# Memory keys and values from unsplit weights, and six convolution taps at other places

### What is the reference?

```python
z = x @ w_in + b_in                                  # 320 tokens, 1024 channels
u = z_a[..., :D_A] * jax.nn.sigmoid(z_a[..., D_A:])  # branch A, D_A = 512
c_a = causal_depthwise_conv(u_full, w_conv_a, b_conv_a)      # 31 taps
y_a = silu(layer_norm(c_a)) @ w_a_out
...
kv = mem_prompt @ w_mem_kv[l]                        # 256 memory tokens, float32
mk, mv = kv[..., :512], kv[..., 512:]                # 4 heads of 128
s = einsum('bthd,bmhd->bhtm', q, mk) * 128 ** -0.5
o = einsum('bhtm,bmhd->bthd', softmax(s), mv)
```

### Which lines change?

The keys and values are computed by `product` from the unsplit weights in the ring and the unsplit memory, so the weights of `k` and `v` are no longer cast and subtracted, and the memory has no low part. A slot of the ring with a `k` or `v` unit is free for the next load once TensorE has used it, where before it was free once VectorE had split it; the memory's slots are free after ScalarE's copy. VectorE does two taps instead of one after `k` 1 and 3 and `v` 1 and 3, none after `zg` 0 and 5, and none are left over at the end. A counter that pads VectorE's program gets one increment more per tile in the dense feed-forward.

```diff
+TAPS_AT = {("k", 1): 2, ("k", 3): 2, ("v", 1): 2, ("v", 3): 2, ("zg", 0): 0, ("zg", 5): 0}
...
-            p.step([(l, "k", n)], (l, "k", n), split=True)
+            p.step([(l, "k", n)], (l, "k", n))
...
-            p.step([(l, "v", m) for m in range(2)] if c == 3 else [], (l, "v", c), split=True)
+            p.step([(l, "v", m) for m in range(2)] if c == 3 else [], (l, "v", c))
...
                 elif u - SLOTS in mem_units:
-                    sp.wait_ge(meml_ready, mem_units.index(u - SLOTS) + 1)
+                    sp.wait_ge(mem_ready, mem_units.index(u - SLOTS) + 1)
...
-                            act.copy(memh[:, 4 * m:4 * m + 4].rearrange("p a b -> p (a b)"), ring[:, u % SLOTS, :])\
-                                .then_inc(memh_ready, 1)
+                            act.copy(mem[:, 4 * m:4 * m + 4].rearrange("p a b -> p (a b)"), ring[:, u % SLOTS, :])\
+                                .then_inc(mem_ready, 1)
...
-                    if j == 3:
-
-                        for n, u in enumerate(mem_units[2 * l:2 * l + 2]):
-                            dve.wait_ge(memh_ready, 2 * l + n + 1)
-                            dve.tensor_tensor(meml[:, 4 * n:4 * n + 4].rearrange("p a b -> p (a b)"),
-                                              ring[:, u % SLOTS, :],
-                                              memh[:, 4 * n:4 * n + 4].rearrange("p a b -> p (a b)").bitcast(F32),
-                                              ALU.subtract).then_inc(meml_ready, 1)
...
-                    tap(taps.pop(0))
-                for k in taps:
-                    tap(k)
+                    for _ in range(TAPS_AT.get(key[1:], 1)):
+                        tap(taps.pop(0))
+                assert not taps
...
                         if f:
                             hidden_lo(f - 1)
+                            dve.sem_inc(dve_placed, 1)
...
-                pe.wait_ge(meml_ready, 2 * (l + 1))
+                pe.wait_ge(mem_ready, 2 * (l + 1))
                 for n in range(H_C):
-                    blocks((l, "k", n), memh, meml, N_MEM)
+                    w = weights(pe, l, "k", n)
+                    take(pe, l, "k", n)
+                    for k in range(KT):
+                        ins = product(bank(l, "k", n)[:, 0:N_MEM], w[:, P * k:P * k + P], mem[:, k], k, KT)
+                    step(ins)
                 for c in range(4):
-                    h, low = parts(pe, l, "v", c)
+                    w = weights(pe, l, "v", c)
                     for m in range(2):
                         if c == 0:
                             take(pe, l, "v", m)
                         for k in (2 * c, 2 * c + 1):
-                            out, cs = bank(l, "v", m), slice(512 * (k % 2), 512 * (k % 2) + 512)
-                            ms = slice(P * m, P * m + P)
-                            pe.matmul(out, memh[:, k, ms], h[:, cs], start=(k == 0), stop=False)
-                            pe.matmul(out, memh[:, k, ms], low[:, cs], start=False, stop=False)
-                            ins = pe.matmul(out, meml[:, k, ms], h[:, cs], start=False, stop=(k == KT - 1))
+                            ins = product(bank(l, "v", m), mem[:, k, P * m:P * m + P],
+                                          w[:, 512 * (k % 2):512 * (k % 2) + 512], k, KT)
                     step(ins)
```

More of the change, by code:

```diff
@@ L405, in trunk @@
         ua, ig, ig_flat = blocks_of(v, JA, LEN_A), blocks_of(v, JB, T), v
-        v, meml = share(JB * T, ("meml", KT, N_MEM))
+        v = cut(JB * T)
         pT, aa = blocks_of(v, 5, 2 * N_MEM), blocks_of(v, JB, T)
         v, oTh = share(JC * T, ("oTh", JC, T))
-        v, memh, hgh = share(JB * T, ("memh", KT, N_MEM), ("hgh", JB, T))
-        rr = blocks_of(v, JB, T)
+        v, hgh = share(JB * T, ("hgh", JB, T))
+        rr, mem = blocks_of(v, JB, T), blocks_of(v, KT, N_MEM)
         gg_flat = cut(JB * T)
@@ L490, in trunk @@
         xt_in = [sem("xt_in0"), sem("xt_in1")]
-        memh_ready, meml_ready = sem("memh_ready"), sem("meml_ready")
+        mem_ready = sem("mem_ready")
         xtl_ready, xn_ready, xn_half = sem("xtl_ready"), sem("xn_ready"), sem("xn_half")
@@ L1039, in _ @@
                 act.wait_ge(spl_ready, 1)
-                act.wait_ge(meml_ready, 2 * (l + 1))
                 for n in range(JB):
```

### What does the profiler show before the change?

The page is one execution under the profiler, slowest core; times in us unless marked ns, Lnnn a source line. Parts: engine busy times, 40 slices in busy tenths (PEclk is TensorE's granted clock), DMA queues, the critical chain, the costliest instruction groups (busy, mean ns, idle before and its releaser), DMA issues.

```text
span 1918.6 us, 30252 instructions
## 1 busy us (share of the span) xinstructions
PE 1806.6 (94%) x11495; PEld 1564.9 (82%) x11496; DVE 1454.7 (76%) x2067; ACT 1050.2 (55%) x1191; POOL 132.1 (7%) x159
## 2 busy tenths in 40 slices
PE   7998999899999999899979999999999999999993
PEld 7887899799987989789957777878787888888782
DVE  6998686665535899868576667888888888886766
ACT  4453654534334535374354566677777676765553
POOL 1110000000000111000012001020202020100000
PEclk9999999999999999999989999999999999999997
DMA  7564344344443554534336669999999999996763
GB/s 265 201 227 180 110 143 145 111 175 154 144 143 114 192 202 167 188 134 142 132 137 254 270 250 390 360 354 357 348 355 351 362 347 376 331 384 218 277 241 90
DMA packets 119393, 447.10 MB, mean 233 GB/s; under 512 B 11056, under 2 KB 11184, under 8 KB 118784
## 3 DMA queue, kind: packets, MB, share of 16 engines
q1 hardware_dynamic: 112288, 424.45, 59.9%
q0 software_dynamic: 7008, 21.34, 3.5%
HBM read 435.68 MB, written 12.67 MB: 234 GB/s over the span
## 4 chain that ended last, share of the span: by engine, by line
PE 39%; issue 4%; DVE 3%; ACT 2%; DMA 2%; SPq 0%; POOLq 0%; DVEq 0%; ACTq 0%; POOL 0%
PE psum L2053 11%; PE psum L2054 11%; PE psum L2055 11%; PE psum L2077 2%; ACT wph L639 2%; DMA e_ring<-experts 1%; DVE wpl L645 1%; PE psum L1767 1%; PE psum L2109 1%; PE psum L2118 1%; DVE hT L1711 0%; DMA out_acc<-arena,rows_out 0%; DVE stats L1201 0%; DVE arena L1704 0%; DMA x<-out_acc 0%
## 5 line engine op out<-in xcount | busy, mean ns | idle before, releaser
L645 DVE TENSOR_TENSOR wpl<-e_ring,wph 128x2048 fp32r<-128x2048 f32 x269 | 607.3, 2291 | 95.0 <-ACT wph L639 93.8
L639 ACT CAST wph<-e_ring 128x2048 fp32r<-128x2048 f32 x269 | 502.3, 1904 | 136.9 <-DMA e_ring<-experts 68.9
L589 DVE TENSOR_TENSOR wl<-ring,wh 128x1024 fp32r<-128x1024 f32 x234 | 285.3, 1224 | 202.6 <-ACT wh L583 201.8
L1781 PE MATMUL psum<-xTh,wh 128*128 128x320 f32 x1184 | 377.4, 319 | 38.7 <-DVE wl L589 22.8
L1782 PE MATMUL psum<-xTl,wh 128*128 128x320 f32 x1184 | 371.8, 314 | 0.0
L1783 PE MATMUL psum<-xTh,wl 128*128 128x320 f32 x1184 | 371.6, 314 | 0.0
L583 ACT CAST wh<-ring 128x1024 fp32r<-128x1024 f32 x234 | 243.5, 1046 | 156.6 <-PE psum L1802 71.2
L2053 PE MATMUL psum<-wph,xe 128*128 128x512 f32 (+1 forms) x768 | 296.3, 386 | 9.2 <-issue 5.3
L2054 PE MATMUL psum<-wph,xe 128*128 128x512 f32 (+1 forms) x768 | 291.0, 379 | 0.0
L2055 PE MATMUL psum<-wpl,xe 128*128 128x512 f32 (+1 forms) x768 | 289.6, 377 | 0.0
L1781 PEld LDWEIGHTS psum<-xTh,wh 128*128 128x128 f32 x1184 | 227.8, 192 | 51.5 <-DVE wl L589 32.1
(11 more groups left out here) (323 smaller groups left out, 2260.9 us busy)
## 6 DMA issues: line engine op xcount, KB each, us to landing
e_ring<-experts SPq DMA_DIRECT2D x264, 1024.0 KB, 6.0
ring<-stream SPq DMA_DIRECT2D x274, 512.0 KB, 3.2
lnp<-rows POOLq DMA_DIRECT2D x4, 1024.0 KB, 6.0
x<-x POOLq DMA_DIRECT2D x3, 512.0 KB, 5.6
arena<-x0T SPq DMA_DIRECT2D x2, 640.0 KB, 5.9
o_a<-arena POOLq DMA_DIRECT2D x2, 540.0 KB, 8.1
o_k<-arena POOLq DMA_DIRECT2D x2, 512.0 KB, 6.4
o_v<-arena POOLq DMA_DIRECT2D x2, 512.0 KB, 8.4
```

Source lines behind the costliest of these rows:

```text
L589: dve.tensor_tensor(wl[:, q % SPLITS, :], ring[:, u % SLOTS, :], wh[:, q % SPLITS, :].bitcast(F32), ALU.subtract).then_inc(lo_done, 1)
L639: act.copy(wph[:, SLOT_OF[m % NPOS], :], ring_place(m).rearrange("p u c -> p (u c)")).then_inc(hi_e, 1)
L645: dve.tensor_tensor(wpl[:, s, :], ring_place(m).rearrange("p u c -> p (u c)"), wph[:, s, :].bitcast(F32), ALU.subtract).then_inc(lo_e, 1)
L1781: pe.matmul(out, h[:, k], hi[:, k], start=(k == 0), stop=False)
```

### How fast was the old version?

| what | value |
|---|---|
| time, median of 3 runs (range) | 1917.83 us (1915.32 to 1918.96) |
| profiled execution: its own time | 1920.39 us |
| profiled execution: span of the trace | 1918.6 us |
| TensorE matmul busy | 1806.6 us, 94%, granted clock 0.978 |
| VectorE busy | 1454.7 us, 76% |
| ScalarE busy | 1050.2 us, 55% |
| DMA | 447.10 MB, mean 233 GB/s |

### What did the forecast say?

TensorE was taken as never resting, with VectorE setting its pace in places. Waits -17.1 us, less 1 that stays, plus 10 to 13 of added work, minus about 1.5 at the values: some 6 us won, 1911.5 us, range 1904 to 1921.

### What happened to the run time?

Change in run time: +0.42%.

| | before | after |
|---|---|---|
| time, median of 6 runs each (range) | 1917.09 us (1915.32 to 1918.96) | 1925.38 us (1922.34 to 1927.78) |
| profiled execution: its own time, span | 1920.39 us, 1918.6 us | 1924.36 us, 1922.6 us |
| TensorE matmul busy | 1806.6 us | 1813.1 us |
| VectorE busy | 1454.7 us | 1432.9 us |
| ScalarE busy | 1050.2 us | 1034.9 us |

The ratio is 1.0042 with a 95% interval of 1.0032 to 1.0053: the change made the kernel slower by 8.3 us, although VectorE, which TensorE was waiting for, has 22 us less to do. The two profiled executions lie 4 us apart, not 8, so the traces show about half of the difference.

A forecast was written before the change was run, and what follows sets the result against it.

The forecast's parts named there:

- Nearly all of the 17.1 us of waits goes: TensorE's waits before projections whose low weights are not made yet, 17.1 us, nearly all go; 1 us stays.
- VectorE will be ahead when the gates begin: At the attention's gates, the run of five taps shrinks to two, about 7 us sooner, so VectorE should be ahead.
- The four extra taps fill the freed time: In the key and value stretch, four extra taps fill VectorE time freed by dropped splits, some 11 us per layer.
- 10 to 13 us more TensorE work, all on the path: Exact key and value products: 0.8 us more per key unit, at most that per value unit, sixteen units over two layers.
- The way to the other side: Waits are late weights, returning behind scalar cast or load; added work nearly alone, about 1928 us; chance of slower 0.14.

### Why was the prediction wrong?

The forecast was 1911.5 us, 6 us faster; the kernel measured 8.3 us slower (1925.38 against 1917.09 us).

**The main cause.** The lead that VectorE wins at the gates of the attention is thrown away there, and what TensorE loses before the gates is passed on whole. The split of the third gate unit needs weights whose load waits until TensorE has used the cached values, and VectorE's program has 15 us of short convolutions behind that split and the fifth gate unit's split behind those. So the fifth gate unit starts 23.5 us after the cached values' product before the change and 23.7 us after it, while VectorE idles 7.69 us before the third unit's split where it had idled 0.67. Counted from the first key product, the fifth gate unit starts 2.0 us later in layer 0 than before the change and 2.1 us later in layer 1. With two convolutions moved ahead of the late splits and nothing else altered, the changed kernel took 1911.07 us, 14.3 us less; the same reorder on the kernel before won 4.2 us.

**What the sum had left out: TensorE's clock.** The wait of 5.73 us also takes the granted clock down to 0.50 for 6.8 us per layer. With the reorder the wait shrinks and the clock stays at 1.00: of the 13.2 us that the traces show as won by it in the two mixings, 3.8 are the clock, and of the 5.2 us on the kernel before 4.0 are. The part of the loss that the traces show is not the clock's: from the fifth gate unit on, at half clock for part of the way, the two layers together take 44.6 us after and 44.9 before.

**"Nearly all of the 17.1 us of waits goes."** This is the step that failed. The waits of TensorE on low weights in the two mixings are still 17.0 us. In layer 0, 2.96 us before the first gate unit are gone, 1.09 us before the fourth are new, 3.94 us before the fifth became 5.73. The sum took VectorE's being late for the cause of these waits; it asked when VectorE would be free, not what its next instruction waits for, here a load that waits for TensorE.

**"VectorE will be ahead when the gates begin."** Right, and no use: it split the first two gate units 5 us sooner.

**"The four extra taps fill the freed time."** Right in size, but it means that nothing was won before the gates. From the first query tap up to and with the split of the third `zb` unit VectorE does 12 splits and 12 taps before, 4 splits and 16 taps after, and that last split begins at 89.06 and at 90.29 us. Four taps of 2.4 us weigh a little more than eight splits of 1.14. With the exact products alone, taps in their old places, the kernel took 1920.22 us; with the taps moved alone, 1940.25 us.

| | taps at old places | taps moved |
|---|---|---|
| split products | 1917.6 us | 1940.3 us |
| exact products | 1920.2 us | 1925.4 us |

So moving the taps costs 5 us with exact products and 23 us without. The exact products alone cost 2.6 us.

**"10 to 13 us more TensorE work, all on the path."** The rate was right: 3.45 us for a key unit, against 2.72. The Trainium skill, "FP8 and Floating Point Precision", section "TensorE Precision Notes", says that a true FP32 product takes four passes through the array. The trace agrees nearly: a product of 256 columns took 13.81 / 32 = 0.43 us where one of rounded parts took 2.72 / 24 = 0.113, a factor of 3.8. What reached the path was wrong: the key and value stretch grew by 2.5 us per layer, not 5 to 6.5, because VectorE already set the pace of the values (13.8 us before, 13.3 after). With a quarter of these products left out, TensorE stood still for 5.95 us before the third `zb` unit and the kernel still took 1923.16 us. So some 2 of the 8 us can be laid to TensorE's longer products (2.2 us less with a quarter of them left out, net of a new stretch at half clock; 2.6 us more with the exact products alone).

**The way to the other side** was named nearly as it came, waits that come back behind the cast and the load, 1928 us. But the slot that holds the load is one with cached values, which the change does not touch, and not one with key or value weights, and the load had waited for it before as well. That the figure came so close is luck: it was put together from the added products standing nearly alone, 10 us of them, where 2 to 3 were measured.

**What stays open.** Of the 8.3 us the profiled pair shows 4.0, nearly all of it in the two mixings: from the first key product to the projection of the attention's output it is 147.50 us before and 148.49 after in layer 0, 146.61 and 149.50 in layer 1, together 3.9 us more. The other 4 us by which the medians differ stand in no trace, and where they arise was not found; without the padding increments the kernel took 1923.88 us, so these are not the bulk of it.

### What carries over to other kernels?

Before time is taken off an engine that another one waits for, follow that engine's program to its next instruction that waits: if that instruction hangs on the waiting engine itself, here through a buffer slot that must first be used, the time won ends there as idle time, and the work queued behind it stays as late as it was. Work with no open dependency belongs ahead of such an instruction; here the changed kernel took 1925.38 us with one order and 1911.07 us with the other. A waiting time in a profile is worth what the chain to it can be shortened by, not its own length, and beside it what the granted clock does around the wait: look at the clock there before the wait is priced.

### What did the runs show of the hardware?

TensorE's granted clock fell to 0.50 in the wait before the fifth gate unit of layer 0 and stayed there for 6.8 us, before the change (a wait of 3.94 us) and after it (5.73 us). Not every wait did this: around the 2.96 us before the first gate unit, in the kernel before, it stayed at 1.00, and behind the 1.88 us before the fifth gate unit of layer 1 it fell, so the length of one wait does not tell.

The same run of five taps on VectorE, 40 instructions without a pause, took 12.55 us in layer 0 and 13.54 us in layer 1 of the kernel after, 0.31 and 0.34 us for each; why was not looked into. The kernel after varied by 5.4 us over its six runs and the kernel before by 3.6 us, and the profiled pair alone would have told half of the difference.
